# Layer 0's attention reordered by query tile: the last query tile of all groups at the end, its top-k selection beside the attention, the first rotation ahead of the attention

### Which function is being tuned?

```python
q, k, v, iq, ik, iw = jnp.split(h @ w_in, A_SPLITS, axis=-1)
q = rope_partial(q.reshape(B, T, N_HEADS, HEAD_DIM), pos)      # also k, iq, ik
...
dots = jnp.einsum('bqhd,bsd->bqhs', iq, ik)
score = jnp.einsum('bqhs,bqh->bqs', jax.nn.relu(dots), iw)
score = jnp.where(causal[None], score, -jnp.inf)
top_score, idx = lax.top_k(score, n_sel)                        # n_sel = 128 of up to 512 keys
...
logits = jnp.einsum('bqkgd,bqnkd->bqkgn', qg, ks) * (HEAD_DIM ** -0.5)   # only selected keys
logits = jnp.where(valid, logits, -jnp.inf)
p = jax.nn.softmax(logits, axis=-1)
o = jnp.einsum('bqkgn,bqnkd->bqkgd', p, vs)
```

### Which lines change?

- In layer 0 the order of the attention's steps becomes: all four groups with query tiles 0 to 2 (24 steps), then the last query tile of all four groups (8 steps). The queries of groups 1 to 3 are projected in steps 0 to 17 (4 parts in four of six steps, a rotation in the other two). The samples' keys are turned from step 18 on.
- The top-k selection of query tile 3 leaves the score stage: its 16 rounds and the final mask run on VectorE in steps 0 to 22 (`late_best`). The 8 rounds of the samples' threshold are spread over steps 0 to 23.
- The queries are kept in OT, the buffer where the attention's outputs go later, and not in a double buffer of their own; a wait of ScalarE for free buffers goes away in both layers.
- The rotation of group 0's queries moves from the attention stage into the end of the score stage, on TensorE between the last two panels and on VectorE ahead of the barrier.
- The matmuls of `pe_busy` are gone in both layers.
- The copy of the reciprocal rows out of PSUM (`spread_rows`) goes from ScalarE to VectorE in layer 0.

```diff
-        qflat = part(GR * TOK, 0)
-        qbuf = qflat.rearrange("p (b a t) -> p b a t", b=2, a=2)
+        spareA = part(GR * TOK, 0)
...
+                if x >= NSC - 1:
+                    pe_qrot(pe, 0, 0, x - NSC + 1, True)
...
                         split_high(act, "q0", 0, 0, h)
-            act.wait_ge(S("at_mm"), 1)
-            act.activation(v520(sq[:, 0, :]), pair(0), ACT.Copy).then_inc(S("at_raw"), 1)
-            act.wait_ge(S("w_used"), used("q0", 0, 0))
-            act.activation(v520(sq[:, 1, :]), pair(3), ACT.Copy).then_inc(S("at_raw"), 1)
+                if x == 16:
+                    act.wait_ge(S("at_mm"), 1)
+                    act.activation(v520(OT[:, 0, :]), pair(0), ACT.Copy).then_inc(S("at_raw"), 1)
+                    act.wait_ge(S("w_used"), used("q0", 0, 0))
+                    act.activation(v520(OT[:, 1, :]), pair(3), ACT.Copy).then_inc(S("at_raw"), 1)
...
-                scores, x = sc[:, 2, :], relu_tile(u)
+                scores, x = maskP[:, QT - 1, :], relu_tile(u)
...
-            for qt in range(1, QT):
+            for qt in range(1, QT - 1):
                 w = (qt + 1) * P
                 scores, m8 = sc[:, qt - 1, 0:w], small[:, 16:24]
                 if qt == 2:
                     causal(dve, ch, 2)
-                if qt == 3:
-                    dve.wait_ge(S("sc_tile"), 1)
                 for n in range(NSEL_P // 8):
                     ch.link(dve.max(m8, scores))
                     ch.link(dve.match_replace(scores, m8, scores, TAKEN))
                     if qt == 1 and n % 2 == 0:
                         weighted(dve, NIH + n // 2)
                 dve.tensor_scalar(maskP[:, qt, 0:w], sc[:, qt - 1, 0:w], 0.5 * TAKEN, NEG, ALU.is_gt, ALU.mult)
+            dve.wait_ge(S("sc_tile"), 1)
+            for t in range(2):
+                rope(dve, 0, t, True)
 
 
         KB_BANKS = (0, 1, 2, 3, 6, 7)
         NST = 2 * QT
         DIGITS = 8
         SUM_COL = 500
-        PICKS = [2, 4, 8, 10, 12, 16, 18, 20]
-        COUNTS = [0, 2, 4, 8, 10, 12, 16, 18]
+        BEST = [s for s in range(22) if s % 4 != 3][0:NSEL_P // 8] + [22]
+        PICKS = [2, 5, 8, 11, 14, 17, 20, 23]
+        COUNTS = [0, 3, 6, 9, 12, 15, 18, 21]
         NSTEP = NKV * NST
-        QPARTS = ({0: (0, 1, 2), 1: (3, 4), 2: (5, 6, 7), 4: (8, 9, 10), 5: (11, 12), 6: (13, 14, 15)},
-                  {0: (0, 1, 2), 1: (3,), 2: (4, 5, 6), 3: (7,), 4: (8, 9, 10), 5: (11, 12), 6: (13, 14), 7: (15,)})
+        QUADS = ([(k // 3, k % 3) for k in range(3 * NKV)] + [(g, QT - 1) for g in range(NKV)], [(k // QT, k % QT) for k in range(QT * NKV)])
+        PART0 = {0: range(0, 4), 1: range(4, 8), 3: range(8, 12), 4: range(12, 16)}
+        PART1 = {0: (0, 1, 2), 1: (3,), 2: (4, 5, 6), 3: (7,), 4: (8, 9, 10), 5: (11, 12), 6: (13, 14), 7: (15,)}
+        PARTS = ({6 * g + x: (g + 1, parts) for g in range(NKV - 1) for x, parts in PART0.items()},
+                 {NST * g + x: (g + 1, parts) for g in range(NKV - 1) for x, parts in PART1.items()})
+        ROTS = {6 * g + x: (g + 1, t) for g in range(NKV - 1) for x, t in ((2, 0), (5, 1))}
+        RAWS = (ROTS, {**{NST * g + 4: (g + 1, 0) for g in range(NKV - 1)}, **{NST * g + NST: (g + 1, 1) for g in range(NKV - 1)}})
+        HIGHS = ({0: (1, 1), 4: (2, 0), 5: (2, 1), 10: (3, 0), 11: (3, 1)},
+                 {0: (1, 1), 6: (2, 0), 8: (2, 1), 14: (3, 0), 16: (3, 1)})
+        KEYS = ([()] * 18 + [(s - 18,) for s in range(18, 24)] + [(6, 7), (8, 9)] + [(s - 16,) for s in range(26, 32)],
+                [()] * 24 + [(2 * x, 2 * x + 1) for x in range(NST)])
...
-        def pe_busy(pe, bank, n):
-
-            for _ in range(n):
-                pe.matmul(ps[:, bank, :], wH[:, 0, 0, 0:P], wH[:, 0, 1:3, :].rearrange("p k c -> p (k c)"), start=True, stop=True)
-
         def pe_keys(pe, l, m):
 
             s = panel_ready(pe, f"K{l}", 0, m // 4)
             pe.wait_ge(S("sp_ka"), m + 1 + 16 * l)
-            pe_busy(pe, 2 * QPAIR + m % 2, 2 if m < 8 else 1)
...
-                g, qt, t = s // NST, s % NST // 2, s % 2
-                w = (qt + 1) * P
-                if s % NST < 2:
+                g, qt = QUADS[l][s // 2]
+                t, w = s % 2, (qt + 1) * P
+                if qt == 0:
                     q_ready(pe, l, n0 + g, t)
...
-                g, x = s // NST, s % NST
                 if s < NSTEP:
                     logits(s)
                 if 1 <= s <= NSTEP:
                     turns(s - 1)
                 if s % 2 == 1 and s >= 3:
                     values((s - 3) // 2)
-                if g + 1 < NKV:
-                    for part in QPARTS[l].get(x, ()):
-                        pe_qpart(pe, f"q{l}", g + 1, n0 + g + 1, part)
-                    if l == 0 and x in (3, 7):
-                        pe_qrot(pe, g + 1, n0 + g + 1, x // 4)
-                elif s < NSTEP:
-                    if x == 0:
-                        pe.wait_ge(S("at_pair"), n0 * 2 + 2 * NKV + 1)
-                    for m in (2 * x, 2 * x + 1):
+                if s in PARTS[l]:
+                    g, parts = PARTS[l][s]
+                    for part in parts:
+                        pe_qpart(pe, f"q{l}", g, n0 + g, part)
+                if l == 0 and s in ROTS:
+                    g, t = ROTS[s]
+                    pe_qrot(pe, g, n0 + g, t)
+                if s < NSTEP:
+                    for m in KEYS[l][s]:
+                        if m == 0:
+                            pe.wait_ge(S("at_pair"), n0 * 2 + 2 * NKV + 1)
                         pe_keys(pe, l, m)
...
-            if g >= 2:
-                act.wait_ge(S("at_s"), l * NSTEP + NST * (g - 1))
-                act.wait_ge(S("at_qall"), n - 1)
-            act.activation(v520(qbuf[:, g % 2, t, :]), pair(QPAIR), ACT.Copy).then_inc(S("at_raw"), 1)
...
-                if l == 0 and s % 2 == 0 and s >= 4:
-                    spread_rows(act, lambda out, x: act.activation(out, x, ACT.Copy), l, (s - 4) // 2)
...
+        def rope(dve, g, t, first=False):
+
+            n = g
+            final = OT[:, 2 * g + t, :]
+            cosine, sine = (rt[:, :], rotS) if first else (sq[:, 0, :], sq[:, 1, :])
+            dve.wait_ge(S("at_raw"), n * 2 + (t + 1))
+            dve.tensor_tensor(cosine, final, const[:, K_COS:K_COS + TOK], ALU.mult).then_inc(S("at_rp"), 1)
+            dve.wait_ge(S("at_rot"), n * 2 + (t + 1))
+            dve.tensor_tensor(v520(sine), pair(QPAIR), v520(const[:, K_SIN:K_SIN + TOK]), ALU.mult).then_inc(S("at_pair"), 1)
+            dve.wait_ge(S("at_rp"), n * 2 + (t + 1))
+            dve.wait_ge(S("at_pair"), n * 2 + (t + 2))
+            dve.tensor_tensor(final, cosine, sine, ALU.add).then_inc(S("at_rope"), 1)
+            dve.wait_ge(S("at_rope"), n * 2 + (t + 1))
...
+            def late_best(s):
+
+                scores, m8 = maskP[:, QT - 1, :], small[:, 16:24]
+                if s < 22:
+                    linked(dve.max(m8, scores))
+                    linked(dve.match_replace(scores, m8, scores, TAKEN))
+                else:
+                    linked(dve.tensor_scalar(scores, scores, 0.5 * TAKEN, NEG, ALU.is_gt, ALU.mult))
+
+            if l == 1:
                 dve_cum(dve)
             for s in range(NSTEP + 3):
-                g, x = s // NST, s % NST
                 if l == 0 and s in PICKS:
                     narrow(PICKS.index(s), s)
                 if s < NSTEP:
@@ -1623,14 +1623,15 @@
                     extend(PICKS.index(s))
                 if l == 0 and s in COUNTS:
                     count(COUNTS.index(s))
+                if l == 0 and s in BEST:
+                    late_best(s)
                 if l == 0 and NST * 3 <= s < NST * 3 + 5:
                     choose(s - NST * 3)
                 if s % 2 == 0 and s >= 4:
-                    if l == 1:
-                        spread_rows(dve, dve.tensor_copy, l, (s - 4) // 2)
+                    spread_rows(dve, dve.tensor_copy, l, (s - 4) // 2)
                     outputs((s - 4) // 2)
-                if l == 0 and x in (3, 7) and g + 1 < NKV:
-                    rope(g + 1, x // 4)
+                if l == 0 and s in ROTS:
+                    rope(dve, *ROTS[s])
...
+            per = len([k for k in range(QT * NKV) if QUADS[l][k][0] == 0 and k < 4])
```

More of the change, by code:

```diff
@@ L297, in build @@
         ikws = part(72)
-        iqN = OT[:, 0:NIH // 2, :]
+        iqN = spareA.rearrange("p (k t) -> p k t", k=NIH // 2)
         ikT = part(TOK)
@@ L307, in build @@
         iwbd = part(P)
+        rotS = part(TOK)
         Rsb = fm.rearrange("p b t -> p (b t)")[0:64, 0:PAST + 1]
@@ L317, in build @@
         rl = part(16)
-        tally = part(PAST + 1)
+        tally = spareA[:, 0:PAST + 1]
         vmore = part(NPG * PC, work0)
@@ L329, in build, with early @@
         at[0] = A_N - KC * TOK
-        def early(n, lo=[0]):
+        def early(n, lo=[4 * TOK]):
             lo[0] += n
@@ L335, in early @@
             return otflat[:, lo[0] - n:lo[0]]
-        lfT = early(PAST + 1)
```

(72 more changed lines are left out.)

### What did one profiled run look like?

One profiled execution on the slowest core, in us unless ns is written; L12 is line 12 of the kernel. 1 busy time (PEld: TensorE's weight loads), 2 busy tenths in 40 slices (PEclk: granted clock), 3 DMA queues, 4 the chain that ended last, 5 costly groups with the idle time before them and its releaser, 6 DMA issues.

```text
span 1568.0 us, 29838 instructions
## 1 busy us (share of the span) xinstructions
PE 1489.4 (95%) x12090; PEld 1323.2 (84%) x12090; DVE 700.7 (45%) x1423; ACT 646.9 (41%) x1182; POOL 217.6 (14%) x320
## 2 busy tenths in 40 slices
PE   7888889998999999999999979999899999999998
PEld 5784567756989999999999867765899999999998
DVE  1537966644363333334344523343364434435444
ACT  5424346663243434344333545673144323334324
POOL 0230622231010000000000532211020000000012
PEclk9898789998999999999999989999999999999999
DMA  9437630047226363635042131035522322322211
GB/s 311 131 130 259 207 135 28 28 146 274 73 83 201 124 201 123 199 125 190 26 146 60 41 136 55 28 108 223 171 65 81 105 83 82 105 80 73 93 56 55
DMA packets 154470, 189.78 MB, mean 121 GB/s; under 512 B 6773, under 2 KB 148381, under 8 KB 150070
## 3 DMA queue, kind: packets, MB, share of 16 engines
q1 hardware_dynamic: 145010, 148.42, 29.6%
q0 software_dynamic: 5504, 36.18, 6.2%
q10 hardware_dynamic: 3856, 3.79, 0.8%
HBM read 183.73 MB, written 4.83 MB: 120 GB/s over the span
## 4 chain that ended last, share of the span: by engine, by line
PE 83%; DVE 6%; issue 4%; DMA 3%; ACT 2%; POOL 2%; SPq 0%; ACTq 0%; DVEq 0%; PEld 0%; POOLq 0%; PEldq 0%
PE ps L555 58%; PE ps L1322 4%; PE ps L1402 2%; PE ps L1390 2%; PE ps L1413 2%; PE ps L581 2%; PE ps L1344 2%; PE ps L1703 1%; PE ps L592 1%; DMA ring<-in_w_in_b 1%; PE ps L661 1%; POOL wL L539 1%; DMA ring<-in_w_ada 1%; PE ps L1418 1%; PE ps L1387 1%
## 5 line engine op out<-in xcount | busy, mean ns | idle before, releaser
L555 PE MATMUL ps<-hH,wH 128*128 128x260 f32 x2608 | 534.4, 286 | 15.8 <-DVEq L422 6.1
L555 PE MATMUL ps<-hH,wL 128*128 128x260 f32 x2608 | 528.3, 284 | 0.0
L555 PE MATMUL ps<-hL,wH 128*128 128x260 f32 x2608 | 527.9, 284 | 0.0
L539 DVE TENSOR_TENSOR wL<-ring,wH 128x1024 fp32r<-128x1024 f32 (+1 forms) x168 | 200.1, 1193 | 523.3 <-ACT wH L533 522.4
L555 PEld LDWEIGHTS ps<-hH,wH 128*128 128x128 f32 x2608 | 405.1, 190 | 25.7 <-issue 10.3
L533 ACT ACTIVATE wH<-ring 128x1024 fp32r<-128x1024 f32 (+1 forms) x182 | 187.9, 1033 | 550.2 <-PE ps L555 532.4
L555 PEld LDWEIGHTS ps<-hH,wL 128*128 128x128 f32 x2608 | 405.0, 190 | 0.0
L555 PEld LDWEIGHTS ps<-hL,wH 128*128 128x128 f32 x2608 | 405.0, 190 | 0.0
L1479 ACT ACTIVATE arena<-arena 128x128 f32<-128x128 f32 (+3 forms) x128 | 72.2, 565 | 86.4 <-DVE arena L1547 73.7
L2035 POOL COPY arena<-arena 128x10 f32 (+1 forms) x44 | 11.0, 250 | 516.5 <-ACT arena L1938 516.5
L1547 DVE CUSTOM_DVE_ANT_0 arena<-ps,const 128x128 f32<-128x128 f32 (+3 forms) x64 | 31.4, 490 | 83.8 <-issue 82.4
(11 more groups left out here) (317 smaller groups left out, 1700.6 us busy)
## 6 DMA issues: line engine op xcount, KB each, us to landing
ring<-in_w_ada SPq DMA_DIRECT2D x48, 1024.0 KB, 7.7
ring<-in_w_up SPq DMA_DIRECT2D x44, 1024.0 KB, 5.1
ring<-in_w_down SPq DMA_DIRECT2D x16, 1024.0 KB, 5.4
ring<-in_w_in_a SPq DMA_DIRECT2D x8, 1024.0 KB, 7.2
ring<-in_w_down SPq DMA_DIRECT2D x8, 768.0 KB, 4.5
ring<-in_w_in_b SPq DMA_DIRECT2D x6, 1024.0 KB, 5.3
ring<-in_w_o_a SPq DMA_DIRECT2D x4, 1024.0 KB, 10.1
ring<-in_w_o_b SPq DMA_DIRECT2D x4, 1024.0 KB, 8.9
```

The costliest lines, as they stand in the source:

```text
L539: eng.tensor_tensor(wL[:, h, 0:nk, 0:cols], panel_view(s)[:, HK * h:HK * h + nk, 0:cols], wH[:, h, 0:nk, 0:cols].bitcast(F32), ALU.subtrac ...
L555: ins = pe.matmul(ps[:, 2 * p + half, 0:HT], w[:, h, kc, t * P:t * P + P], mov[:, k0 + kc, half * HT:half * HT + HT], start=(first and kc ...
```

### How long did it take before?

| | |
|---|---|
| time, median of 3 | 1571.67 us (1571.64 to 1571.67) |
| the profiled execution | 1570.12 us, its span 1568.0 us |
| busy, share of the span | TensorE 95%, VectorE 45%, ScalarE 41%, GpSimd 14% |
| the granted TensorE clock, mean | 0.974 |
| layer 0: barrier, attention's first query matmul, first score of the samples | about 207.9 us, 215.08 us, 345.95 us |
| chain of waits, layer 0: groups 0 to 2 end with a rotation on VectorE | at 245.6, 277.9 and 310 us |
| layer 1: last group of the attention | about 1029 to 1064.35 us |
| busy from 215 to 235 us | TensorE 19.89 of 20 us, VectorE 13.64, ScalarE 10.65 |
| busy from 318 to 340 us | TensorE 21.80 of 22 us, VectorE 11.73, ScalarE 18.44 |
| chain of waits: 18 query matmuls; 4 of the logits; 8 transposes; 16 with the values (qt 3) | 2.15; 1.06; 1.02; 1.9 us |

### What did the forecast say?

It took TensorE to bound layer 0's attention before the change. Layer 0 at about +8 us with the start, less 4 us in layer 1, made +4 us: 1575.5 us, between 1564 and 1585, slower at 0.42.

### What happened to the run time?

New time over old: 1.0047, so close to no change.

| kernel | median, us | ratio to the kernel before (95% interval) |
|---|---|---|
| before | 1571.67 | |
| changed | 1578.09 (1575.49 to 1579.83) | 1.0047 (1.0034 to 1.0059) |

The change made the kernel slower by 0.47%, about 7.4 us by the ratio (the two medians differ by 6.4). The profiled execution of the changed kernel is the slowest of its seven (1579.83 us, span 1577.7 us), so the spans differ by 9.7 us, of which some 2.4 us arise after the last down projection has begun.

The account below looks back on a forecast made before the run.

Parts of the forecast that it names:

- the top-k's leaving: Score stage: the leaving top-k rounds end before the last panels do, so their removal alone gives nothing.
- Start: Layer 0, before the first query matmul: the early rotation pushes the barrier back by about 2 us; price +2 us.
- Steps 0 to 17: Layer 0's attention: VectorE's work piles up in steps with the rotation, whose sine product frees TensorE's PSUM bank; 83 us.
- floor of 74 of TensorE: Layer 0, steps 0 to 17: TensorE has about 74 us, 34 projection, 5 rotations, 34 narrow tiles.
- about 80 us: VectorE's work in steps 0 to 17: 14 top-k rounds, six threshold rounds, six rotations, 36 masked reductions, and copies.
- Steps 18 to 31: End of layer 0's attention: ScalarE sets the pace; 19 us for six narrow steps, 32 for eight wide, 4 tail.
- the tail: Last term of steps 18 to 31 in layer 0's attention, up to the samples' scores: 4 us.
- Sum of layer 0: Layer 0 with the start: about +8 us; from the start to the samples' scores about 138 us against 131.
- Layer 1: Attention of layer 1: removing 24 filler matmuls frees 5.6 us of TensorE, of which ScalarE's work lets 4 through.

### Why was the prediction right or wrong?

**The direction and the range were right.** 1575.5 us in a range of 1564 to 1585 was forecast, slower the likeliest; it took 1578.09 us, 7.4 us more than before by the ratio where 4 were forecast. The main cause is the top-k of the last query tile on VectorE beside the attention: with it alone back in the score stage the kernel took 1567.33 us, 0.68% (10.7 us) less than the changed one, and layer 0's attention 131.9 us instead of 142.3. The second is the new order of the steps: with that back too, the attention took 126.9 us and the kernel 1562.15 us. What the change took away works the other way: the kernel before without its filler matmuls took 1563.61 us, 7.0 us less than before by the medians and 8.2 by the ratio. The effects do not simply add: with the first rotation alone moved back behind the barrier the changed kernel took 5.8 us less, but in the old order, with the top-k in the score stage, the early rotation together with the queries in OT and the rows on VectorE cost nothing that shows (ratios 0.9945 with them, 0.9948 without). The early rotation without the top-k beside it was not tested alone in the new order.

**That the top-k's leaving frees nothing in the score stage: right.** The stage was said to end with its panels, not with VectorE. In the changed kernel, without that top-k, VectorE idles there for 28.1 us and the last panels run at the same time as before (203.76 and 203.77 us). So 22 us of VectorE's time left a place where they cost nothing.

**Start, forecast +2 us for the early rotation: right in size.** The first query matmul starts at 217.10 us instead of 215.08, since VectorE's last rotation sum ends at 210.1 us, behind the old barrier (207.9). Over all kernels measured, the four with the early rotation start at 217.1 to 218.8 us and the three without it at 214.7 to 216.5. With the rotation alone back behind the barrier the changed kernel gained more than that, 4.2 us at the samples' first score in the trace. Of these, 2.4 are the start, and 0.5 the first 24 query matmuls, which took 5.08 us instead of 5.54. The other 1.3 lie where the clock fell at 260 us in one trace and not in the other, with the same waits ahead of it. In the changed kernel TensorE stands idle for 6.3 us, where the rotation used to fill part of the wait, and runs those matmuls at a granted clock of 0.50; at 1.00 they take 2.9. Most of that price is not new, as before the change the clock was 0.50 there as well (18 matmuls in 4.10 us, the same time for each). The Trainium skill says of this gate, on its page "TensorE: Matmul & The Clock Gate", section "Part 1: The HAM clock gate", that "the default state is throttled, and activity releases the throttle"; the trace agrees, 0.50 (1.2 GHz) behind 6.3 us of idle and 1.00 (2.4 GHz) later.

**Steps 0 to 17 (those with query matmuls or a rotation), forecast 83 us against a floor of 74 of TensorE: right, with one term wrong.** The trace has 84.1 us to the last sine product, 76.6 without top-k. The mechanism was put as VectorE's work piling up in the steps with the rotation, ahead of the sine product that frees TensorE's PSUM bank, and that is shown. With the same 16 rounds placed so that none of them stands in those steps (12 of them in this stretch, 14 in the changed kernel) the stretch took 76.8 us and the kernel 1571.54, while VectorE was nearly as busy (59.2 us, against 61.5). The waits for the sine product were 4.3 us, and the matmuls at a low clock behind one of them (4.67 us for 24 at 260 us, instead of 2.88) 1.8 more. The total of "about 80 us" for VectorE was too high, though: its busy time there was 61.5 of 85 us, and the terms named for it in the forecast come to 64 without the copies. VectorE was never full; it was late at one point. As 83 us is only a little above that wrong total, its closeness is in part luck.

**Steps 18 to 31, forecast 55 us with ScalarE setting the pace: the step that failed.** The terms were 19 us for the six narrower steps, 32 for the eight of the last query tile and 4 for the tail. They took 58.2 us from the last sine product: 20.4 for the six steps, and 37.9 for the eight and the tail. ScalarE did not set the pace. It was busy for only 40.05 of 57.4 us, and waited 14.1 us for VectorE's masked reductions; without top-k it still waited 10.1 and the stretch took 55.3. The steps there are a chain: logits on TensorE, reduction on VectorE (0.69 us for each of two heads at 512 keys), exponential on ScalarE, transposes. The forecast added up the instructions of one engine and left the hand-overs out. In the eight steps and the tail TensorE was busy for 33.5 of 37.9 us, ScalarE for 27.7. All kernels with the new order took these 37.9 us, with the top-k beside the attention or without it, so the top-k's 2.9 us lie wholly in the six steps ahead: 20.4 us with two rounds and the mask in them, 17.4 with none, 21.7 with four rounds and the mask. TensorE's clock has a part in this. It fell once to 0.50 in these steps in each of the three kernels with the top-k there (in the changed one from 306 to 308 us) and stayed at 1.00 without it; TensorE's busy time over the whole stretch was 49.0 us against 47.7, which puts up to 1.4 of the 2.9 us down to the clock. The share of the rows copied on VectorE was not measured. In the old order only 8 steps run without query matmuls to fill the gaps, in the new one 14, and TensorE's idle time in the attention is 8.2 us in the new order and 4.2 in the old (both with the top-k in the score stage). That fits the 5.0 us of the order, but how much of them the hand-overs make and how much the place of the key turns was not measured apart.

**Sum of layer 0, forecast +8 us: it was +13.5 at the samples' first score** (359.44 against 345.95): 2.0 of the start and 11.4 of the attention. The forecast's own terms, 2 for the start and 7 for the attention, make 9, and so +5 for the kernel and not +4; the slip is small against the 4.4 us that the attention had too little. By single traces the 11.4 are 10.4 of top-k, 5.0 of the order, minus 2.9 for the fillers, minus 1.1 left for the rest (the copy of the rows on VectorE, the queries' new place and the rotation's), which is less than one trace can tell. About 2 us were given back before layer 1: the kernel before waited 5.9 us for the first output panel of layer 0 in its chain of waits, and no such wait stands in the changed kernel's chain there.

**Layer 1, forecast -4 us: right, with 4.8 measured.** 24 filler matmuls were said to cost 5.6 us of TensorE of which ScalarE, with about 29 us of work, lets 4 through. From the first query matmul to the samples' first score layer 1 took 146.4 us before, 141.5 after, and 141.8 in the kernel before with nothing but the fillers removed, at a granted clock of 1.00 in the last group either way. ScalarE was no bound, though: without the fillers it was busy for 24.5 us of a last group of 32.0.

**A reading that would have misled.** In the changed kernel's first stretch TensorE's matmuls were busy for 78.8 of 85 us (93%), and in the run without top-k for 76.1 of 77.3 (98%), with the same matmuls. The busy time itself grew by 2.7 us, 1.8 of it where the clock fell at 260 us, and so it hides part of the 7.5 us. The Trainium skill, page "Perfetto Trace Analysis", section "Identifying the Most-Contended Engine", calls matmul busy time no good measure of how close TensorE is to its limit, and names the share of weight loads as one of two in its place; that share is 73% (62.4 of 85) and 78% (60.5 of 77.3) here, which leaves room for TensorE in both kernels where the matmul share hardly does. What cost the time shows in neither share, but in the list of TensorE's waits.

### What carries over to other kernels?

Ahead of moving work from a stage where an engine idles for free to one where it has gaps, find the one result in each step that the bounding engine waits for, and put the moved work behind it: the rounds in steps 0 to 17 cost 7.5 us when five of the 14 stood ahead of that result, and 0.2 us when none of 12 did. Steps that depend on each other across three engines need independent work between them. An order that puts most of that filling work first can leave a tail that no engine's sum explains: here 37.9 us with ScalarE busy for 27.7 and TensorE for 33.5. And when a wait is unavoidable, leave in it the work that can be done there: TensorE's wait for the split weights was 2.5 us with the rotation in it and 6.3 with the rotation moved ahead.

### What did the runs show of the hardware?

- 24 matmuls of 128x260 took 2.9 us at a granted clock of 1.00, 4.7 at 0.64 and 5.5 at 0.50.
- Behind a wait of 6.3 us TensorE ran at 0.50. It did so behind a wait of 2.0 us in the kernel before as well, where the clock had been at 0.50 since 210 us, after little work between 205 and 208 us (0.9 us busy of 3).
- When a stretch with repeated waits loses its clock is not fixed. TensorE waited four times for the sine product (up to 1.5 us) in the changed kernel and in the one with the rotation behind the barrier; the clock fell at 260 us in the first alone. In steps 18 to 23 it fell once in both, and in the kernel with the rounds moved (0.50 from 314 to 316 us), but not with the top-k back in the score stage. The fall at 260 us cost 1.8 us. Over the stretch from step 18 on, TensorE was busy 1.4 to 1.8 us longer in these three kernels than where the clock stayed at 1.00.
- The 24 filler matmuls of each layer did nothing for the clock: without them it stayed at 1.00 in both last groups, and the kernel before took 7.0 us less by the medians.
